# A two-block transformer kernel on one core: decay arguments, silu of z and the order of the first loads

**Trace summary.** How to read it: one execution, slowest core, us unless ns; L and a number is a source line. 1 busy time by engine, 2 the same in 40 slices (tenths; PEclk the granted TensorE clock), 3 DMA queues, 4 the chain that set the end, 5 groups by cost and what they waited for, 6 DMA issues and landing times.

```text
span 2513.7 us, 33602 instructions
## 1 busy us (share of the span) xinstructions
PE 2331.4 (93%) x12952; PEld 1946.8 (77%) x12952; DVE 1849.0 (74%) x2733; ACT 1313.3 (52%) x2087; POOL 979.3 (39%) x632
## 2 busy tenths in 40 slices
PE   6998999999998989999999889999999988899999
PEld 5777777887777767787787767799878877677997
DVE  4676858974677769986976676599579676756993
ACT  5355464445455464445555555467455555555763
POOL 1242345641332435642533364234334334542342
PEclk9999999999999999999999999999999999999999
DMA  6344549984344449984453434546644435444554
GB/s 189 89 121 134 159 151 312 329 277 120 93 130 134 147 151 323 309 271 143 137 147 103 136 125 150 176 143 187 191 146 148 118 110 147 130 159 143 177 180 138
DMA packets 265246, 419.33 MB, mean 167 GB/s; under 512 B 13248, under 2 KB 136448, under 8 KB 264960
## 3 DMA queue, kind: packets, MB, share of 16 engines
q1 hardware_dynamic: 245952, 355.78, 45.4%
q0 software_dynamic: 14432, 52.96, 6.2%
q10 hardware_dynamic: 4704, 8.46, 1.1%
HBM read 416.03 MB, written 1.11 MB: 166 GB/s over the span
## 4 chain that ended last, share of the span: by engine, by line
DVE 39%; PE 39%; ACT 12%; issue 7%; POOL 1%; DMA 1%; DVEq 0%; SPq 0%; ACTq 0%; POOLq 0%
PE bank L631 38%; DVE w_lo L1745 8%; DVE arena L1771 8%; ACT w_hi L1166 4%; DVE prob L1771 3%; DVE probT L1771 3%; DVE tmp L1763 2%; DVE tmp L1771 2%; DVE prob L1768 2%; DVE arena L1763 2%; ACT L1168 1%; DVE probT L1768 1%; ACT prob L1169 1%; ACT arena L1168 1%; POOL w_lo L2537 1%
## 5 line engine op out<-in xcount | busy, mean ns | idle before, releaser
L631 PE MATMUL bank<-w_hi,arena_r 128*128 128x512 f32 (+1 forms) x3584 | 1153.2, 395 | 61.7 <-DVE w_lo L1745 24.8
L2537 POOL TENSOR_TENSOR w_lo<-raw,w_hi 128x1024 fp32r<-128x1024 f32 (+1 forms) x240 | 598.9, 2495 | 912.2 <-ACT w_hi L1166 911.4
L1166 ACT ACTIVATE w_hi<-raw 128x1024 fp32r<-128x1024 f32 x672 | 696.8, 1050 | 485.1 <-PE bank L631 467.1
L1745 DVE TENSOR_TENSOR w_lo<-raw,w_hi 128x1024 fp32r<-128x1024 f32 (+1 forms) x432 | 632.7, 1474 | 399.1 <-ACT w_hi L1166 390.7
L631 PEld LDWEIGHTS bank<-w_hi,arena_r 128*128 128x128 f32 x3584 | 675.8, 190 | 231.4 <-DVE w_lo L1745 41.9
L631 PE MATMUL bank<-w_lo,arena_r 128*128 128x512 f32 (+1 forms) x1792 | 697.0, 389 | 0.0
L631 PE MATMUL bank<-arena_r,w_hi 128*128 128x256 f32 x3648 | 683.7, 289 | 6.2 <-DVE arena_r L1771 3.1
L631 PEld LDWEIGHTS bank<-arena_r,w_hi 128*128 128x128 f32 x3648 | 579.2, 195 | 28.9 <-issue 25.0
L631 PE MATMUL bank<-arena_r,w_lo 128*128 128x256 f32 x1824 | 520.8, 286 | 0.0
L631 PEld LDWEIGHTS bank<-w_lo,arena_r 128*128 128x128 f32 x1792 | 340.7, 190 | 63.9 <-issue 0.5
L631 PEld LDWEIGHTS bank<-arena_r,w_lo 128*128 128x128 f32 x1824 | 355.0, 195 | 0.0
(11 more groups left out here) (198 smaller groups left out, 2294.0 us busy)
## 6 DMA issues: line engine op xcount, KB each, us to landing
raw<-in_w_in SPq DMA_DIRECT2D x284, 512.0 KB, 3.7
raw<-in_w_up SPq DMA_DIRECT2D x132, 512.0 KB, 4.6
arena<-in_w_ada POOLq DMA_DIRECT2D x96, 512.0 KB, 6.1
raw<-in_w_down SPq DMA_DIRECT2D x88, 512.0 KB, 4.7
raw<-in_w_gate SPq DMA_DIRECT2D x44, 512.0 KB, 5.7
raw<-in_w_out SPq DMA_DIRECT2D x32, 512.0 KB, 4.4
raw<-in_w_so SPq DMA_DIRECT2D x32, 512.0 KB, 4.2
raw<-in_w_ro SPq DMA_DIRECT2D x16, 512.0 KB, 4.7
```

Of the source, the lines that this page charges most:

```text
L631: return e.matmul(out, lhsT, rhs, start=start, stop=stop, skip_group_check=skip)
L1166: return e.activation(out, in_, func, scale=scale)
L1745: e.tensor_tensor(w_lo[u % SPLIT][:, 0:n * width], raw[u % RAW][:, 0:n * width], h.bitcast(F32), ALU.subtract).then_inc(*up("lo_by_vector" ...
L2537: e.tensor_tensor(w_lo[u % SPLIT][:, 0:n * width], raw[u % RAW][:, 0:n * width], h.bitcast(F32), ALU.subtract).then_inc(*up("lo_by_gpsimd" ...
```

**Starting point.**

| what | value |
|---|---|
| median of 3 runs | 2504.01 us (2500.49 to 2521.64) |
| the profiled execution: its own time, its span | 2515.89 us, 2513.7 us |
| TensorE, matmul busy | 2331.4 us, 93% |
| VectorE busy | 1849.0 us, 74% |
| ScalarE busy | 1313.3 us, 52% |
| GpSimd busy | 979.3 us, 39% |
| chain that ended last | VectorE 39%, TensorE 39%, ScalarE 12% |

**Computes.**

```python
# first block, layer 0
cos, sin = rope_tables(positions, dim)          # angles, then sines and cosines
h = rms_norm(x, ln_mix_pre[l]); proj = h @ w_in[l]
...
# second block, each layer: state-space part, 32 heads of width 64, 4 groups, one chunk of 256 tokens
xbc = silu(causal_dwconv(xbc, ssm_conv_w[l], ssm_conv_b[l]))
a_cs = cumsum(a_dt)                             # per head, over tokens
decay = exp(a_cs[t] - a_cs[s]) for s <= t       # 256 x 256 per head, lower triangle
y = (C @ B.T * decay) @ (xs * dt) + xs * d_skip
y = y * silu(z)                                 # z: 2048 columns
y = rms_norm_2(y in 4 groups, ssm_norm_g[l]); o_ssm = y @ w_ssm_o[l]
```

**Change tried.** The odd heads' decay arguments are made on ScalarE, as two Relus of (sum of the row's token minus that of the column, `pcs` being the sums without the sign), and their Exp takes a scale of -1; the even heads' stay on VectorE. The pairs of `z_a` go through Silu as they leave PSUM, those of `z_b` between the silus of xbc ahead of the scan; pairs 6 and 7 keep their place. At the start x is loaded first and positions behind the first five weight units; the squares of x wait for x alone, with the root's table loaded ahead, and the angles, sines and cosines move from ahead of the first normalization to behind the first linear layer `cq` (`tables_end`).

```diff
-        small = sb("small", [P, 80 + 4 * SH])
+        small = sb("small", [P, 80 + 6 * SH])
+        pcs = small[:, 80 + 4 * SH:80 + 6 * SH]
 sync:
-            e.dma_start(con[:, 0:hot], A["consts"][:, 0:hot])...
-            e.dma_start(pos_i[:, :], A["positions"])...
             e.dma_start(xres[:, :, :], A["x"]...)
+            e.dma_start(con[:, 0:hot], A["consts"][:, 0:hot])...
             e.dma_start(vec[:, :], A["vectors"])...
                 if u == 4:
+                    e.dma_start(pos_i[:, :], A["positions"])...
 tensor start:
-                q.wait_ge(*at("positions landed"))
-                q.wait_ge(*at("vectors landed"))
+                q.wait_ge(*at("first constants"))
 scalar start:
                 q.wait_ge(*at("eps set"))
-                q.wait_ge(*at("positions landed"))
+                last_table(q, ACT.Sqrt)
                 q.wait_ge(*at("x landed"))
-                q.wait_ge(*at("vectors landed"))
 scalar norm, first one:
-                    table_sines(2, 0, "half sines")
                     hi(0)
+                    q.wait_ge(*at("vectors landed"))
 scalar tables_end:
                 q.wait_ge(*at("all constants"))
+                table_sines(2, 0, "half sines")
                 act(cact[:, :], ccol[:, :], ACT.Silu)...
 scalar linear, z_a, z_b, z_c:
-                        act(zbuf[:, two(n), :], pair, ACT.Copy)...
+                        func = ACT.Silu if name == "z_a" else ACT.Copy
+                        act(zbuf[:, two(n), :], pair, func)...
 scalar time_steps:
                 act(ncs, banks[7][:, 0, 0:2 * SH], ACT.Copy, scale=-1.0)...
+                act(pcs, banks[7][:, 0, 0:2 * SH], ACT.Copy)...
 scalar xbc_silu, after every fourth pair:
+                        i = 3 + n // 4
+                        q.wait_ge(*at("z raw", l, i))
+                        act(zbuf[:, two(i), :], zbuf[:, two(i), :], ACT.Silu)...
 scalar scan:
-                        q.wait_ge(*at("decay args", l, h))
-                        act(f[:, 0:384], f[:, 0:384], ACT.Exp)...
+                        if h % 2:
+                            q.wait_ge(*at("step rows landed", l, h // 2))
+                            q.wait_ge(*at("pcs copied", l))
+                            if h > 4:
+                                q.wait_ge(*at("y made", l, h - 5))
+                            act(f[:, 0:S], row, ACT.Relu, bias=pcs[:, h:h + 1], scale=-1.0)...
+                            act(f[:, S:S + P], row[:, P:S], ACT.Relu, bias=pcs[:, SH + h:SH + h + 1], scale=-1.0)...
+                            q.wait_ge(*at("decay fall", l, h, 1))
+                        else:
+                            q.wait_ge(*at("decay args", l, h))
+                        act(f[:, 0:384], f[:, 0:384], ACT.Exp, scale=-1.0 if h % 2 else 1.0)...
 scalar gate_and_norm:
-                for i in range(8):
+                for i in (6, 7):
                     act(z, z, ACT.Silu)...
 vector start:
-                q.wait_ge(*at("positions landed"))
-                angles()
                 q.wait_ge(*at("vectors landed"))
 vector tables_end:
-                cosines(2, 0)
                 q.wait_ge(*at("all constants"))
+                angles()
+                cosines(2, 0)
 vector norm:
-                if x_before(l, tag) is None:
-                    lo(0)
                 for t in range(TT):
                     ...
                         ts("ve_norm", ("xn", l, tag, t, h), flat(tmp[2 * t + h]), xres[:, t, cols(h)], r, ...)
+                if x_before(l, tag) is None:
+                    lo(0)
 vector scan:
-                    if h < SH:
+                    if h < SH and h % 2 == 0:
                         ...
```

More of the change, by code:

```diff
@@ L595, in sync @@
             hot = CON["eps"][1]
-            e.dma_start(con[:, 0:hot], A["consts"][:, 0:hot]).then_inc(*up("constants_landed", "first constants", by=16))
-            e.dma_start(pos_i[:, :], A["positions"]).then_inc(
-                *up("constants_landed", "positions landed", by=16))
             e.dma_start(xres[:, :, :], A["x"].rearrange("p (t d) -> p t d", t=TT)).then_inc(
                 *up("x_landed", "x landed", by=16))
+            e.dma_start(con[:, 0:hot], A["consts"][:, 0:hot]).then_inc(*up("constants_landed", "first constants", by=16))
             e.dma_start(vec[:, :], A["vectors"]).then_inc(*up("vectors_landed", "vectors landed", by=16))
@@ L617, in sync @@
                 if u == 4:
+                    e.dma_start(pos_i[:, :], A["positions"]).then_inc(*up("tables_landed", "positions landed", by=16))
                     e.dma_start(ccol[:, :], A["c"]).then_inc(*up("tables_landed", "c landed", by=16))
@@ L1411, in linear @@
                         n = i + {"z_a": 0, "z_b": 3, "z_c": 6}[name]
-                        act(zbuf[:, two(n), :], pair, ACT.Copy).then_inc(*up("ac_sink", *emptied))
-                        alias("z raw", l, n, of=emptied)
+                        func = ACT.Silu if name == "z_a" else ACT.Copy
+                        act(zbuf[:, two(n), :], pair, func).then_inc(*up("ac_sink", *emptied))
+                        alias("z silu" if name == "z_a" else "z raw", l, n, of=emptied)
             def latent_squares(l):
@@ L1623, in time_steps @@
                 act(ncs, banks[7][:, 0, 0:2 * SH], ACT.Copy, scale=-1.0).then_inc(*up("ac_steps", "ncs copied", l))
+                act(pcs, banks[7][:, 0, 0:2 * SH], ACT.Copy).then_inc(*up("ac_steps", "pcs copied", l))
                 act(dtT, banks[7][:, 0, 2 * SH:4 * SH], ACT.Copy).then_inc(*up("ac_steps", "dtT copied", l))
@@ L1644, in xbc_silu @@
                     if n % 4 == 3:
+                        i = 3 + n // 4
+                        q.wait_ge(*at("z raw", l, i))
+                        act(zbuf[:, two(i), :], zbuf[:, two(i), :], ACT.Silu).then_inc(*up("ac_xbc", "z silu", l, i))
                         yield
@@ L1649, in scan @@
                     if h < SH:
-                        f = decays[h % 5]
-                        q.wait_ge(*at("decay args", l, h))
-                        act(f[:, 0:384], f[:, 0:384], ACT.Exp).then_inc(*up("ac_scan", "decays", l, h))
+                        f, row = decays[h % 5], step_rows[h // 2 % 4][:, h % 2, :]
+                        if h % 2:
[3 more added lines that the diff above has]
+                                q.wait_ge(*at("y made", l, h - 5))
+                            act(f[:, 0:S], row, ACT.Relu, bias=pcs[:, h:h + 1], scale=-1.0).then_inc(
+                                *up("ac_scan", "decay fall", l, h, 0))
+                            act(f[:, S:S + P], row[:, P:S], ACT.Relu, bias=pcs[:, SH + h:SH + h + 1], scale=-1.0).then_inc(
+                                *up("ac_scan", "decay fall", l, h, 1))
+                            q.wait_ge(*at("decay fall", l, h, 1))
+                        else:
+                            q.wait_ge(*at("decay args", l, h))
+                        act(f[:, 0:384], f[:, 0:384], ACT.Exp, scale=-1.0 if h % 2 else 1.0).then_inc(*up("ac_scan", "decays", l, h))
                         if h % 2 and h // 2 + 4 < SH // 2:
@@ L1826, in tables_end @@
             def tables_end():
+                q.wait_ge(*at("all constants"))
+                angles()
                 cosines(2, 0)
-                q.wait_ge(*at("all constants"))
                 yield
```

**After the run.** Change in run time: -1.0%.

The changed kernel takes 2480.54 us (median of 4 runs, 2475.83 to 2484.78) against 2509.9 us of the kernel before (4 runs): ratio 0.9899, 95% interval 0.9874 to 0.9924. The recorded ratio counts executions in the chip's fast state alone; the two medians would give 0.9883. The forecast was 2484 us.

A forecast was written before the change was run, and what follows sets the result against it. The prediction took VectorE to set the scan's pace, with TensorE's idle capping the gain there. Its terms, 2 x (6 + 2) + 4 = 20 us, gave 2484 us, range 2466 to 2502 us.

The forecast's parts named there:

- the three terms: Gains: 6 us a layer in the scan, 2 us a layer behind it, 4 us net at the start.
- The start: Kernel start: x first and root's table ahead bring scaling about 10 us sooner; angles and sines return most, 4 us net.
- 19.7 us of chain a layer: Scan: the change takes half of the decay arguments' 39.4 us of chain a layer from VectorE.
- TensorE's idle caps it at 9 us.: Scan: TensorE idles 9.1 us in 60, so the gain cannot exceed 9 us; 6 us a layer taken.
- ScalarE has room for 13 us of Relus.: Scan: 16 pairs of Relus at 0.8 us add 13 us; ScalarE's work of about 45 us fits.
- the way to the other side: Scan: Relus make ScalarE the pacer and delay weights, 34 us on the chain, 2534 us; chance 0.06 slower by over 1%.
- Six silus ahead of the scan.: Behind the scan: six of eight silus leave ScalarE, 3.2 us; part hidden behind matmuls, so 2 us a layer.

**Why the prediction was right, and where it was not.**

The time, 2480.54 us, lies in the range forecast (2466 to 2502 us), 3.5 us below the likeliest case, and it moved the way that was forecast; the interval of the ratio, 0.9874 to 0.9924, leaves open whether the gain is more or less than 1%. The stages where the gain came from were named rightly. Two of the three terms were too small: the scan gave 2 x 8.2 us in place of 2 x 6, and the stretch behind it 2 x 3.0 us in place of 2 x 2. The start gave 6.4 us between the two profiles in place of 4, but 3.6 to 7.5 us depending on which traces are compared, so its term is not shown to be off. Together that is 26 to 30 us in place of 20; the medians differ by 29.4 us. That the time came within 3.5 us of the forecast is in part luck: the forecast took its 20 us from 2504.0 us, the median of three runs, and with a fourth run the kernel before stands at 2509.9 us.

**The main cause.** Over half of the gain comes from moving the odd heads' decay arguments off VectorE. Moved alone, they took the kernel from 2504.82 to 2488.81 us (ratio 0.9938, 0.9916 to 0.996) and the scan from 69.7 to 61.55 us in each layer, all of the scan's gain. More than half of the time that this takes from VectorE is not work but waits for GpSimd. In the kernel before, an argument of 256 columns took 0.34 us beside an idle GpSimd and 0.98 us in the mean where a GpSimd instruction ran (128 columns: 0.28 and 1.07 us), and 13 of the 64 ended within 0.12 us of one; so 64 arguments took 44.5 us in a scan of 69.7 us, where all of them at the shorter durations would take 20 us (an estimate). The 32 that stayed took 20.9 us, so 23.6 us left VectorE, of which the work is 10 us by the same estimate. With all of them left on VectorE, but in a form with its second tensor operand in PSUM, the memory that matmuls write to, that takes 0.47 us whatever GpSimd does (128 columns: 0.34 us; 26.0 us for all 64), the scan fell to 61.93 us in both layers and the kernel took 2489.38 us, in one run. The Relus on ScalarE took 0.49 us (256 columns) and 0.39 us (128) beside the same GpSimd work.

The Trainium skill says this in "SBUF — State Buffer", section "Who interferes with whom": a VectorE operation in a 2-port mode, which tensor_scalar is named as able to enter, and GpSimd exclude each other for a whole instruction, while a VectorE operation with at most one input in SBUF, the main on-chip memory, outside these modes does not contend. The trace agrees, with 3.41 us for two tensor_scalar, the second of which ends with GpSimd's 2.41 us instruction, and 0.73 us for two of the other form.

**Half of the arguments, "19.7 us of chain a layer".** The reading was right: within the scan alone the arguments have 56.5% of the chain, 39.4 us, and after the change 6.6 us. What the step had wrong is what this time is. It took all of it for VectorE's work, while over half of the arguments' time was time in which GpSimd held VectorE up, which another form on VectorE gives back as well. And 32.8 us less of arguments in the chain made the scan only 8.2 us shorter, because other waits took their place: ScalarE's own Relu and Exp have 19.3% of the chain within the scan after, and TensorE 24.9%.

**"TensorE's idle caps it at 9 us."** This step failed, though its number came near the measured 8.2 us; that was chance. With VectorE's arguments left out altogether the scan took 51.2 us, 18.5 us less than before and 10.3 us less than with the change, with TensorE busy from end to end, while the idle time that the records show for TensorE in the whole scan of before is 11.2 us. For the same matmuls at the same granted clock its busy time was 58.5 us before, 54.5 us after and 51.2 us then, so the first two hold waits that the records do not show as idle. What held the gain at 8.2 us was the even heads' half, which still goes from VectorE to ScalarE: ScalarE waited 19.3 us for it. VectorE runs its arguments in one queue with the low parts of weights, which wait for ScalarE's high parts (14.8 us in the changed scan), and the chain after runs through ScalarE's high part, VectorE's low part, an argument and ScalarE's Exp several times over. Writing the remaining arguments in the form that GpSimd does not hold up gave 2 us of the 10.3. That the ring of the two engines makes up the other 8 us fits the waits, but no run isolates it: leaving the arguments out took away VectorE's operations and the hand-over together.

**ScalarE has room for 13 us of Relus.** Right: a pair of Relus took 0.88 us where 0.8 was estimated, ScalarE's busy time in the scan rose by 10.8 us to 44.1 us, and the way to the other side, ScalarE as the pacer that holds up the weights, did not come about. The scan holds one table load before and after, so Relu brought none with it.

**Six silus ahead of the scan.** Forecast at 2 us a layer, measured at 3.0 us, and it is independent of the scan: 17.10 us behind an unchanged scan of 69.67 us, 20.46 us with the silus in their old place behind the short scan. Nearly all of the 3.2 us of six silus came off: TensorE had 2.4 us of idle time in this stretch before and has none after.

**The start.** That VectorE's first scaling comes about 10 us sooner, most of which returns at the angles and sines with 4 us left, was right in kind: between the two profiles the first matmul came 12.9 us sooner, and 6.4 us were left by matmul 150. ScalarE waited 4.33 us for the angles and then loaded two tables, and the next weight rounding came behind that. A part of what returned was not foreseen: TensorE idled 5.47 us meanwhile, its granted clock was 0.50 afterwards, and it made 30 matmuls (numbers 120 to 150) in 6.25 us that had taken 3.97 us. In a kernel that makes the tables two steps later these waits went, but TensorE then idled 7.04 us further on, and by matmul 300 the start was only 4.3 us ahead: the table work, which lay under the loads before the change, has to be paid somewhere.

**What to carry to other kernels.**

Before moving work off a busy engine, compare the durations of one operation in one trace: if the same tensor_scalar takes 0.34 us in one place and three times that in another, and ends with GpSimd's instructions, part of its busy time is a wait, and another form of the operation on the same engine may give what a move gives. It is the operand in PSUM that did it here, and not the name of the operation: in the first block a scalar_tensor_tensor of 512 columns with both tensor inputs in SBUF took 0.75 us beside an idle GpSimd and 2.53 to 2.78 us when GpSimd had begun a low part of weights just ahead of it. TensorE's idle time by the records is no cap on a gain; leave the suspected work out once and see how short the stage gets. And compare two traces stage by stage at the same matmul: here two executions differ by 10.6 us in a stretch that no change touched, and by up to 2.9 us in a start of the same code.

**What the runs showed that was not expected.**

TensorE's clock at the start of the changed kernel: after it had idled 5.47 us the granted clock was 0.50 (1.2 GHz) for the next 5.93 us, and 0.99 behind that. From windows of the changed kernel, with the width of the window, then busy us (and instructions) of PE, PEld, DVE, ACT and POOL, the granted clock, DMA share and GB/s:

```profile
34.44:40.37 5.93, 5.93 (x22) 5.40 (x23) 1.22 (x1) 1.19 (x2) 0.00 (x0) 0.50 0.85 259
40.37:45.00 4.63, 4.63 (x40) 4.63 (x40) 1.68 (x1) 3.22 (x5) 2.14 (x1) 0.99 0.01 2
```

The stretch of 500 matmuls in the first block's last layer, the same in the two kernels and six variants of them, took 95.5 us in two traces, 98.4 to 98.6 us in three and 105.9 to 106.1 us in three, the kernel before among these, with VectorE busy 93 us in the shortest and 104 us in the longest for the same work. The traces show where it lies, in VectorE's low parts of weights. In the long form of the kernel before 7 of 16 took 3.40 to 3.45 us, each begun while GpSimd was already making a low part of its own; the other nine took 1.21 to 1.22 us, as all 16 did in the short form of the changed kernel, where GpSimd begins none ahead of them. One of each, first the long form, then the short one:

```profile
990.68 3.42 DVE L1745 TENSOR_TENSOR w_lo<-raw,w_hi 128x1024 fp32r<-128x1024 f32 x1
990.35 2.67 POOL L2537 TENSOR_TENSOR w_lo<-raw,w_hi 128x1024 fp32r<-128x1024 f32 x1 [0.88 <-ACT w_hi L1166]
```

```profile
987.37 1.22 DVE L1760 TENSOR_TENSOR w_lo<-raw,w_hi 128x1024 fp32r<-128x1024 f32 x1
987.50 3.32 POOL L2551 TENSOR_TENSOR w_lo<-raw,w_hi 128x1024 fp32r<-128x1024 f32 x1 [0.68 <-ACT w_hi L1165]
```

VectorE's 16 low parts took 34.9 us together in the long form and 19.5 us in the short one. What sets the order of the two engines was not tried.
